# A decoder block in float32: the input projection by Strassen's scheme, with the sums of quarters on VectorE

**Profiler page.** One profiled execution on the slowest core, in us unless ns is written; L12 is line 12 of the kernel. 1 busy time (PEld: TensorE's weight loads), 2 busy tenths in 40 slices (PEclk: granted clock), 3 DMA queues, 4 the chain that ended last, 5 costly groups with the idle time before them and its releaser, 6 DMA issues.

```text
span 1800.3 us, 16066 instructions
## 1 busy us (share of the span) xinstructions
PE 1440.6 (80%) x6022; PEld 614.4 (34%) x6022; DVE 247.4 (14%) x632; ACT 208.0 (12%) x428; POOL 44.7 (2%) x108
## 2 busy tenths in 40 slices
PE   8999999999999999997766566576665765766755
PEld 4444444445454444444212222132122221321311
DVE  2000000133333111002002020020010200201103
ACT  1000000122323200001001010010010100100101
POOL 0011000000000000001000000000000000000000
PEclk9999999999999999998879878798797787977987
DMA  8443444443333354553999999999999999999994
GB/s 299 172 147 140 167 160 140 140 140 140 129 118 126 140 205 166 198 225 117 417 422 422 422 421 422 422 422 422 422 422 422 422 422 421 422 422 422 422 421 192
DMA packets 116905, 526.22 MB, mean 292 GB/s; under 512 B 8577, under 2 KB 8913, under 8 KB 67345
## 3 DMA queue, kind: packets, MB, share of 16 engines
q1 hardware_dynamic: 115872, 524.32, 73.1%
q0 software_dynamic: 416, 1.38, 0.4%
q10 hardware_dynamic: 592, 0.21, 0.0%
HBM read 523.77 MB, written 2.10 MB: 292 GB/s over the span
## 4 chain that ended last, share of the span: by engine, by line
PE 54%; DMA 38%; SPq 5%; DVE 1%; issue 1%; DVEq 0%; ACT 0%; ACTq 0%
PE bank L554 31%; DMA ring<-in_w_up_gate 25%; DMA ring<-in_w_down 13%; PE bank L679 6%; PE bank L661 6%; PE bank L762 5%; SPq L337 5%; PE bank L779 3%; DMA x_tok<-in_x 0%; PE bank L736 0%; PE bank L727 0%; PE bank L632 0%; PE bank L591 0%; DVE qkv L1243 0%; PE bank L595 0%
## 5 line engine op out<-in xcount | busy, mean ns | idle before, releaser
L554 PE MATMUL bank<-ring,hT 128*128 128x512 f32 x1280 | 554.9, 592 | 1.7 <-DVE hT L973 1.7
L554 PEld LDWEIGHTS bank<-ring,hT 128*128 128x128 f32 x1280 | 241.2, 190 | 292.7 <-issue 290.3
L762 PE MATMUL bank<-ring,hT 128*32 128x512 f32 x1024 | 156.1, 764 | 109.5 <-DMA ring<-in_w_up_gate 67.4
L779 PE MATMUL bank<-ring,small_mem 128*32 128x512 f32 x512 | 99.4, 947 | 62.5 <-DMA ring<-in_w_down 62.5
L762 PEld LDWEIGHTS bank<-ring,hT 128*32 128x32 f32 x1024 | 43.9, 135 | 210.3 <-issue 210.1
L679 PE MATMUL bank<-ring,hT 128*128 128x512 f32 x256 | 111.3, 593 | 0.7 <-ACT hT L875 0.7
L661 PE MATMUL bank<-ring,qkv 128*128 128x512 f32 x256 | 110.4, 592 | 0.0
L762 PE MATMUL bank<-qkv,hT 128*32 128x512 f32 x512 | 69.5, 691 | 40.2 <-DMA qkv<-in_w_up 33.5
L762 PE MATMUL bank<-gates,hT 128*32 128x512 f32 x512 | 71.5, 708 | 22.8 <-DMA gates<-in_w_up_gate 22.8
L736 PE MATMUL bank<-mask_upto,qkv 128*128 128x128 f32 x512 | 67.1, 286 | 20.2 <-DVEq L1202 20.2
L779 PE MATMUL bank<-gates,small_mem 128*32 128x512 f32 x256 | 47.5, 911 | 41.8 <-DMA gates<-in_w_down 41.8
(11 more groups left out here) (206 smaller groups left out, 688.4 us busy)
## 6 DMA issues: line engine op xcount, KB each, us to landing
qkv<-in_w_up SPq DMA_DIRECT2D x64, 1024.0 KB, 24.6
gates<-in_w_up_gate SPq DMA_DIRECT2D x64, 1024.0 KB, 27.2
ring<-in_w_up SPq DMA_DIRECT2D x64, 1024.0 KB, 26.2
ring<-in_w_up_gate SPq DMA_DIRECT2D x64, 1024.0 KB, 27.5
ring<-in_w_down SPq DMA_DIRECT2D x64, 1024.0 KB, 26.8
ring<-in_w_in SPq DMA_DIRECT2D x48, 1024.0 KB, 7.2
ring<-in_w_gate SPq DMA_DIRECT2D x32, 1024.0 KB, 6.6
qkv<-in_w_down SPq DMA_DIRECT2D x32, 1024.0 KB, 26.4
```

Source lines behind the costliest of these rows:

```text
L554: mm = pe.matmul(bank[2 * j + t][:], hT[:, KH * half + k, t * P:(t + 1) * P], slot(s)[:, k], start=(step == 0 and k == 4 * q), stop=(step ...
L762: mm = pe.matmul(bank[w][c, :], xgT[:, k, c], weights[j][:, kk], start=(k == 0), stop=(k == KD - 1), tile_position=(0, j * SLOTS))
L779: mm = pe.matmul(bank[4 + b][c, :], actT[:, f, c], weights[j][:, b], start=(f == 0), stop=(f == FF // P - 1), tile_position=(0, j * SLOTS))
```

**Timings so far.**

- median of 3 runs: 1801.38 us (1801.19 to 1801.80)
- the profiled execution's own time: 1801.98 us
- its span in the trace: 1800.3 us
- PE busy (matmul): 1440.6 us, 80% of the span
- DVE busy: 247.4 us, 14%
- ACT busy: 208.0 us, 12%
- POOL busy: 44.7 us, 2%
- moved from and to memory: 526.22 MB, mean 292 GB/s

**Task.**

```python
h = rms_norm(x, g_mix[l])          # x: (1, 256, 2048)
proj = h @ w_in[l]                 # w_in: (2048, 6144)
dq, dk, dv, sq, sk, sv = jnp.split(proj, SPLIT_POINTS, axis=-1)
...
gates = jax.nn.sigmoid((h @ w_gate[l]).astype(f32)).reshape(b, s, N_BRANCHES, d)
```

**Change tried.** The 256 tokens times 2048 features by 2048 features times 1024 columns of one turn are seen as a product of 2x2 quarters: two token tiles by two halves of the features (8 tiles each), and two halves of the features by two blocks of columns. The plain way takes 8 products of quarters. The changed kernel takes 7, with sums of quarters ahead of them and sums of products behind them, in five of the six turns. The first turn stays plain.

- **Loads.** A slot now holds a chunk: 2 feature tiles of the upper half and 2 of the lower half, for 1024 columns. `quarter(s, h, j)` is the part of slot s in half h and column block j. A turn is four chunks (`CHUNKS`), one slot each. Sizes and counts of the transfers are the same.
- **The first turn.** It goes by chunks, in four banks at once. Between its second and third chunk PE makes two 128x128 matmuls of `ones` by `diag`, which put each token's `rstd_in` on every partition of bank 4. With it DVE makes the scaled token quarters a11, a12, a22 and, with four sums, s1 to s4; so the products come out scaled.
- **The five other turns.** For each chunk PE makes 7 products of 2 matmuls each, into banks 4, 5, 6, 0, 1, 2, 3. DVE makes four sums of weights for each chunk, 1024 elements wide: w1, one in place in the slot, w2 and w4, each with one buffer. They are made one chunk ahead: while PE works on chunk c, DVE makes those of chunk c+1 as their buffers come free (`product_made`, `slots_used`), and PE waits for `weights_mixed`.
- **Results.** At the end of a turn ACT copies bank 4 to `qkv` (`first_copied`) and DVE makes 7 sums of `qkv` and a bank (`product_added`). The first product of the next turn waits for the copy, the second for the fourth sum, the fourth for the seventh. `proj_act` and `proj_dve` are raised by two at the turn's end.

The diff, without the new semaphores and unchanged lines between its pieces:

```diff
+    CHUNKS = 4
...
+        a11, a12, a22 = (part(gates_flat, (1 + n) * KH * P, KH, P) for n in range(3))
+        w1, w2, w4 = (part(gates_flat, (4 + n) * KH * P, 2, BLK) for n in range(3))
+        diag = part(gates_flat, 7 * KH * P, TT, P)
...
+        s1, s2, s3, s4 = (part(small_mem, (1 + n) * KH * P, KH, P) for n in range(4))
...
-        w_in_d = w_in[0].rearrange("(h q k p) (b n) -> h q b p k n", h=2, q=2, p=P, n=BLK)
+        w_in_d = w_in[0].rearrange("(h c k p) (i n) -> c h i p k n", h=2, c=CHUNKS, p=P, n=2 * BLK)
...
+        def quarter(s, h, j):
+            return slots[s].rearrange("p (h k j n) -> p h j k n", h=2, k=2, j=2)[:, h, j]
...
             with sp.Fori(0, TURN_GATE) as i:
                 for s in range(RING):
-                    load(s, i, [w_in_d[s % 2, q].rearrange("(i j) p k n -> i j p k n", j=PAIR)[i, s // 2]
-                                for q in range(2)])
+                    load(s, i, [w_in_d[s, h][i] for h in range(2)])
...
-            with pe.Fori(0, TURN_GATE) as i:
-                for j in range(PAIR):
-                    project(i * PAIR + j, j, i, lambda q: None)
+            for c in range(CHUNKS):
+                if c == 2:
+                    pe.wait_ge(diag_made, 1)
+                    for t in range(TT):
+                        mm = pe.matmul(bank[4][:, t * P:(t + 1) * P], ones[:], diag[:, t], start=True, stop=True)
+                    mm.then_inc(rstd_spread, 1)
+                for h in (1, 0):
+                    pe.wait_ge(slot_full[c][h], 16)
+                    for k in range(2):
+                        for j in range(PAIR):
+                            for t in range(TT):
+                                mm = pe.matmul(bank[2 * j + t][:], hT[:, KH * h + 2 * c + k, t * P:(t + 1) * P],
+                                               quarter(c, h, j)[:, k], start=(c == 0 and h == 1 and k == 0),
+                                               stop=(c == CHUNKS - 1 and h == 0 and k == 1))
+                mm.then_inc(slots_used, 1)
+
+            pe.wait_ge(tokens_mixed, 1)
+            with pe.Fori(0, TURN_GATE - 1) as i:
+                for c in range(CHUNKS):
+                    def product(n, a, b):
+                        for k in range(2):
+                            mm = pe.matmul(bank[n][:], a[:, 2 * c + k], b[:, k], start=(c == 0 and k == 0),
+                                           stop=(c == CHUNKS - 1 and k == 1))
+                        return mm
+
+                    mixed_before = i * (4 * CHUNKS) + 4 * c
+                    if c == 0:
+                        pe.wait_ge(first_copied, i + 1)
+                    pe.wait_ge(slot_full[c][0], i * 16 + 32)
+                    product(4, a11, quarter(c, 0, 0)).then_inc(product_made, 1)
+                    if c == 0:
+                        pe.wait_ge(product_added, i * 7 + 4)
+                    pe.wait_ge(slot_full[c][1], i * 16 + 32)
+                    product(5, a12, quarter(c, 1, 0)).then_inc(product_made, 1)
+                    product(6, s4, quarter(c, 1, 1)).then_inc(product_made, 1)
+                    if c == 0:
+                        pe.wait_ge(product_added, i * 7 + 7)
+                    pe.wait_ge(weights_mixed, mixed_before + 1)
+                    product(0, s1, w1).then_inc(product_made, 1)
+                    pe.wait_ge(weights_mixed, mixed_before + 2)
+                    product(1, s3, quarter(c, 0, 1)).then_inc(product_made, 1)
+                    pe.wait_ge(weights_mixed, mixed_before + 3)
+                    product(2, s2, w2).then_inc(product_made, 1)
+                    pe.wait_ge(weights_mixed, mixed_before + 4)
+                    product(3, a22, w4).then_inc(slots_used, 1)
 
 
             def attend(head, step):
@@ -622,6 +679,8 @@
                         mm = pe.transpose(bank[6][:, t * P:(t + 1) * P], diff[:, t * P:(t + 1) * P], ident[:])
                     mm.then_inc(head_turned, 1)
 
+            pe.wait_ge(first_copied, TURN_GATE)
+            pe.wait_ge(product_added, TURN_GATE * 7 - 5)
             with pe.Fori(0, GATE_BLOCKS // PAIR) as i:
                 for j in range(PAIR):
                     head = i * PAIR + j
@@ -824,10 +883,14 @@
                 act.activation(dst, bank[2 * j][:], ACT.Copy, scale=rstd_in[:, 0:1]).then_inc(proj_act, 1)
 
             act.wait_ge(rstd_made, 1)
-            with act.Fori(0, TURN_GATE) as i:
-                for j in range(PAIR):
-                    dst = qkv_cols[:, 0].rearrange("p (i j) n -> p i j n", j=PAIR)[:, i, j]
-                    copy_block(i * PAIR + j, j, dst)
+            act.wait_ge(slots_used, RING + CHUNKS)
+            for j in range(PAIR):
+                act.activation(qkv_cols[:, 0, j], bank[2 * j][:], ACT.Copy, scale=rstd_in[:, 0:1]).then_inc(proj_act, 1)
+            act.drain().then_inc(first_copied, 1)
+            with act.Fori(0, TURN_GATE - 1) as i:
+                act.wait_ge(product_made, i * (6 * CHUNKS) + (6 * (CHUNKS - 1) + 1))
+                act.activation(qkv_cols[:, 0, PAIR:].rearrange("p (i j) n -> p i j n", j=PAIR)[:, i, 0],
+                               bank[4][:], ACT.Copy).then_inc(first_copied, 1)
 
             with act.Fori(0, GATE_BLOCKS // PAIR) as i:
                 for j in range(PAIR):
@@ -1020,9 +1083,79 @@
                 dve.wait_ge(slots_used, (n + 1) * 2 + RING)
                 dve.tensor_scalar(dst, bank[2 * j + 1][:], rstd_in[:, 1:2], None, ALU.mult).then_inc(proj_dve, 1)
 
-            with dve.Fori(0, TURN_GATE) as i:
-                for j in range(PAIR):
-                    copy_block(i * PAIR + j, j, qkv_cols[:, 1].rearrange("p (i j) n -> p i j n", j=PAIR)[:, i, j])
+            for t in range(TT):
+                dve.tensor_scalar(diag[:, t], ident[:], rstd_in[:, t:t + 1], None, ALU.mult)
+            dve.drain().then_inc(diag_made, 1)
+            dve.wait_ge(rstd_spread, 1)
+            for a, h, t in ((a22, 1, 1), (s3, 0, 1), (a11, 0, 0), (a12, 1, 0)):
+                dve.tensor_tensor(a, hT[:, h * KH:(h + 1) * KH, t * P:(t + 1) * P],
+                                  bank[4][:, t * P:(t + 1) * P].unsqueeze(1).broadcast_to([P, KH, P]), ALU.mult)
+            dve.drain()
+            dve.tensor_tensor(s1, s3, a22, ALU.add)
+            dve.tensor_tensor(s3, a11, s3, ALU.subtract)
+            dve.drain()
+            dve.tensor_tensor(s2, s1, a11, ALU.subtract)
+            dve.drain()
+            dve.tensor_tensor(s4, a12, s2, ALU.subtract)
+            dve.drain().then_inc(tokens_mixed, 1)
+
+            def mix_early(i, c, free):
+
+                dve.wait_ge(slot_full[c][0], i * 16 + 32)
+                if free is not None:
+                    dve.wait_ge(product_made, free + 4)
+                dve.tensor_tensor(w1, quarter(c, 0, 1), quarter(c, 0, 0), ALU.subtract).then_inc(weights_mixed, 1)
+                dve.wait_ge(slot_full[c][1], i * 16 + 32)
+                dve.tensor_tensor(quarter(c, 0, 1), quarter(c, 1, 1), quarter(c, 0, 1),
+                                  ALU.subtract).then_inc(weights_mixed, 1)
+                dve.drain()
+
+            def mix_late(c, free, used):
+
+                if free is not None:
+                    dve.wait_ge(product_made, free + 6)
+                dve.tensor_tensor(w2, quarter(c, 0, 1), quarter(c, 0, 0), ALU.add).then_inc(weights_mixed, 1)
+                dve.drain()
+                if free is not None:
+                    dve.wait_ge(slots_used, used)
+                dve.tensor_tensor(w4, w2, quarter(c, 1, 0), ALU.subtract).then_inc(weights_mixed, 1)
+
+            def super_block(i, last):
+                d = qkv_cols[:, :, PAIR:].rearrange("p t (i j) n -> p t i j n", j=PAIR)[:, :, i]
+                for c in range(CHUNKS):
+                    free = i * (6 * CHUNKS) + 6 * c
+                    used = i * CHUNKS + (RING + CHUNKS + c + 1)
+                    ending = c == CHUNKS - 1
+                    following = not (ending and last)
+                    if following:
+                        mix_early(i + 1 if ending else i, (c + 1) % CHUNKS, free)
+                    if ending:
+                        dve.wait_ge(product_made, free + 6)
+                        dve.wait_ge(first_copied, i + 2)
+                        dve.tensor_tensor(d[:, 0, 1], d[:, 0, 0], bank[2][:], ALU.add).then_inc(product_added, 1)
+                        dve.tensor_tensor(d[:, 0, 0], d[:, 0, 0], bank[5][:], ALU.add).then_inc(product_added, 1)
+                        dve.drain()
+                        dve.tensor_tensor(d[:, 1, 1], d[:, 0, 1], bank[1][:], ALU.add).then_inc(product_added, 1)
+                        dve.tensor_tensor(d[:, 0, 1], d[:, 0, 1], bank[6][:], ALU.add).then_inc(product_added, 1)
+                        dve.drain()
+                        dve.tensor_tensor(d[:, 0, 1], d[:, 0, 1], bank[0][:], ALU.add).then_inc(product_added, 1)
+                        dve.wait_ge(slots_used, used)
```

(16 more changed lines are left out.)

7 lines of the change are left out of this document (added).

**Outcome.** The kernel now needs 1.5% less time.

The changed kernel takes 1775.41 us as the median of 4 runs (1770.41 to 1775.68), against 1801.59 us for the kernel before in the same rounds. The ratio is 0.9846 with a 95% interval from 0.9828 to 0.9865. The forecast was 1772.0 us in a range from 1768.5 to 1779.5, so the time lies inside it, 3.4 us above the likeliest value. The gain is 26.2 us where 29.4 were forecast. The profiled execution took 1775.68 us, with a span of 1774.0 us.

A forecast was written before the change was run, and what follows sets the result against it. PE was taken to bound the kernel first, the experts' transfers later. 34.4 - 0.4 - 1.7 - 0.4 - 2.5 = 29.4 us saved from 1801.38 gave 1772.0 us, range 1768.5 to 1779.5.

The forecast's parts named there:

- The matmuls left out: Five turns of the input projection lose 8 matmuls each, 40 x 0.859 = 34.4 us of PE, all on the path.
- The boundaries between products: Waits between the pairs of matmuls on PE, each pair to one bank: taken as 0, upper bound 12.6 us over 140 products.
- the pauses: Rival: PE pauses 0.09 us at each boundary between products, 12.6 us come back, 1784.6 us; chance 9%.
- the emptied array: Rival: PE's array empties at each product, 0.35 us per boundary, 49 us, 1821 us; 4% together with DVE setting the pace.
- DVE's sums: Four 1024-wide weight sums per chunk, 1.22 us each, 4.9 us beside PE's 12.03 us; hidden, least slack 7.6 us.
- The start of PE: PE's start at 13.79 us, set by the first load, might move by -0.4 to +0.3 us; taken as 0.
- The spread of rstd_in: Two added 128x128 matmuls on PE's path in the first turn: 0.2 to 0.43 us, taken as 0.4.
- First seam: First turn to second: PE's first product waits until ACT has copied two banks, 1.6 to 1.8 us, taken as 1.7.
- The four seams after it: Between later turns the second product waits for DVE's fourth sum: 0 to 0.4 us each, taken as 0.1, 0.4 in all.
- Last seam: Last turn to w_gate: PE idles 2.5 us until DVE's seventh sum is released at T+3.36; bounds 2.2 to 3.2 us.
- The clock: Rival: PE's clock falls after the idle times at first and last seam, 1.7 us each, 1773.7 or 1775.4 us; chance 11%.
- the rival with two falls: The clock rival's case of falls at both first and last seam: 1775.4 us, within the 11% for one or two falls.

The follow-up runs named there:

- the last kernel above: The kernel before with only 5 and 3 matmuls of no use in the two idle times around the router: 1798.70 us, 0.9985 of before.

**Why the prediction was right, and where it was off.**

- **The matmuls left out**: forecast 34.4 us. Five turns took 311.18 - 70.72 = 240.46 us, 48.09 each against 48.10. Right.
- **The boundaries between products**: forecast 0, bounds 0 to 12.6 us. The pace within a chunk is 0.4295 us a record. Right, so the pauses and the emptied array are out.
- **DVE's sums**: forecast 1.22 us each and hidden. They take 1.22 us in the median, and PE never waits for them. Right; made twice they are still hidden but for 0.4 us at each turn's end. The least slack isn't the 7.6 us of the text, though. At a turn's end the seven sums of results stand ahead of w2 and w4 on DVE, which the text left out: w2 is done at 122.36 + 1.22 = 123.58 us, and PE's product with it starts at 127.49, 3.9 us later.

```profile
122.36 1.22 DVE L1117 TENSOR_TENSOR gates<-ring 128x1024 f32<-128x1024 f32 x1
...
127.49 1.88 PE L612 MATMUL bank<-gates,small_mem 128*128 128x512 f32 x4
```

- **The start of PE**: forecast 0, bounds -0.4 to +0.3. It came at 13.53 in place of 13.80, -0.27 us. But it lies between 12.95 and 13.53 in the profiles of the changed kernel and its variants, and was 13.45 in the last kernel above, whose w_in is that of before: this is spread between executions, and no effect of the change is shown.
- **The spread of rstd_in**: forecast 0.4 us. The next matmul starts 0.45 us behind it (41.10 to 41.55). Right.
- **First seam**: forecast 1.7 us. The first turn's last record ends its place at 65.58 + 8 x 0.4295 = 69.02 and PE goes on at 70.72, 1.70 us. Right.
- **The four seams after it**: forecast 0.1 us each, measured 0.02 (eight records in 3.62 in place of 3.60).
- **Last seam**: forecast 2.5 us, with the release at T+3.36. w_gate started at T+3.51, 2.64 us later than behind transposes that nothing delays (T+0.87). Near: DVE's seventh sum ended at 314.30, T+3.12, and the drain and the release behind it took 0.39 us where 0.15 were put down.
- **The clock**: this is the step that failed. The text gave a fall at a seam 11 in 100, because PE would come "out of 48 us without a pause", and named the two seams as places. At the first seam there was no fall (clock 1.00 from 69 to 77 us). At the last one it came in two of the four profiles that have the 2.3 us of idle time, the changed kernel's and that with the sums made twice, and, by the groups of the times, in most executions. The other place stood in no sum: at the experts' start the clock is low in every profile without matmuls of no use there, of before as well, and it comes back ahead of the 32 records or behind most of them. The profiled execution of before, from which each term was taken, had the early return. The earlier trace rows don't show that the clock behind one and the same idle time is a matter of chance. The sum without it, 1772.0, belongs to the executions without these two losses; the one profiled took 1771.28 us, and 1770.41 us was perhaps another. The median, as its time and the profile of 1775.68 us say, holds both.

Put together, the terms on PE and DVE gave 29.4 us and 29.41 were measured from the start of w_in to w_gate, partly because small misses cancel: the four seams cost 0.3 us less than forecast, the last seam and the spread 0.2 us more. The median lies 3.4 us above the forecast, and the clock alone makes 3.9 us between the two profiles of this kernel (1.66 at the seam, 2.14 and 0.14 at the experts' start). Its price of 1.7 us a fall was right for the seam; its chance and its second place were wrong. That the rival with two falls gives 1775.4, the measured median, is luck: it put the second one at the first seam. And the bounds of the seams alone ended at 1774.5; the median lies in the range because the range left room for the clock and for pauses. The Trainium skill, "TensorE: Matmul & The Clock Gate", section "HAM oscillation — how this bites in real kernels", describes bursts of matmuls that start at the half clock behind each wait for loads; the trace agrees on the two levels, 1.00 and 0.50, and shows the fall behind a wait of 2.3 us for DVE, in some executions and not in others.

What stays open: why the changed kernel has the late return at the experts' start more often than before. By their times some six or seven of its nine runs hold it, of the 43 of the kernel before nine are above 1803 us. Whether the earlier time of that place or something else decides it wasn't tried.

**What to carry to other kernels.**

Trading matmuls for vector sums paid here while VectorE's work per step stayed below TensorE's (4.9 and some 9 us against 12.03), and then the seams were what it cost: list each place where a bank or buffer is waited for at the start and end of the scheme, and order the last products so that only one sum stands behind the last matmul. An idle time of TensorE can cost twice, once as waiting and once as a lower clock behind it, as the 2.3 us at the last seam did in two of four profiles; filling it with matmuls of no use is worth a try (here 2.3 us at one seam and 3 us at the router). And one profiled execution doesn't show which of its pieces come and go: look at the groups in the run times before a term is set to nothing.

**What the runs showed of the hardware.**

- **Clock by chance.** Behind 2.30 and 2.31 us of idle time the granted clock of the same program was once 1.00 and once 0.50 for some 3.5 us.
- **DVE and POOL in each other's way.** In the changed kernel DVE's sums meet POOL's rotary embedding, and both slow down. Timeline after:

```profile
131.08 0.76 POOL L465 TENSOR_TENSOR gates<-qkv,cos 128x256 f32<-128x256 f32 x1
131.12 2.49 DVE L1121 TENSOR_TENSOR gates<-gates,ring 128x1024 f32<-128x1024 f32 x1 [0.43 <-PE bank L612]
...
131.76 0.76 POOL L466 TENSOR_TENSOR gates<-qkv,sin 128x256 f32<-128x256 f32 x1
132.44 1.75 POOL L467 TENSOR_TENSOR gates<-qkv,cos 128x256 f32<-128x256 f32 x1
```

A sum of 1.22 us took 2.49 us beside three operations of POOL, and the third of them, 0.74 us in the kernel before, took 1.75 us. The sum was done at 133.61 us, some 7.6 us ahead of its product, which hid it; in a kernel nearer to DVE's limit it would not be hidden. The Trainium skill, "SBUF — State Buffer", section "Who interferes with whom", states that a vector instruction with two inputs in SBUF contends with a GpSimd instruction that reads SBUF; the trace agrees, with the numbers beside it.
